# Triangular inverse of the delta rule: 64x64 halves as whole matrices, or as 32x32 blocks in compact 32-column matrices with four array tiles

## The chip, the cores and the metric

One core of one Trainium2 chip. The core has TensorE (PE, with its weight loads shown apart as PEld), VectorE (DVE), ScalarE (ACT), GpSimd (POOL) and SyncE (SP). The metric is the device time of one execution of the whole program, in microseconds. The kernel before has a median of 1248.56 us over 3 runs (1245.83 to 1252.12). For this kernel, what a measurement can tell from no change is about 0.5%, some 6 us.

## The reference

One layer of an encoder: a conditioning product, an input projection, a token mixer with two groups of heads (bidirectional gated DeltaNet, 8 heads of 64, and neighbourhood attention), an output projection, and a hierarchical mixture of experts. Everything is float32. The change touches only the DeltaNet part, which works in chunks of 64 tokens, 8 chunks, in both directions:

```python
m = where(strict, einsum("bhnid,bhnjd->bhnij", k_beta, k) * decay, 0.0)      # 64x64, strictly lower
t_inv = triangular_solve(m + eye, eye, left_side=True, lower=True, unit_diagonal=True)
u = einsum("bhnij,bhnje->bhnie", t_inv, v * beta[..., None])
w = einsum("bhnij,bhnjd->bhnid", t_inv, k_beta * exp(g_cum)[..., None])
...
v_new = u_c - w_c @ state;  o_c = q_c @ state + a_c @ v_new
state = state * exp(gl_c) + k_c.T @ v_new                                      # chunk after chunk
```

For each chunk, head and direction a 64x64 unit triangular matrix is inverted: 8 x 8 x 2 = 128 inverses.

## The kernel before

The program is six stages, one after another, each with a barrier behind it: `project`, `attend`, `delta`, `route`, `experts`, `finish`. The change is in `delta` and in the constants it uses.

`delta` puts the forward direction on partitions 0 to 63 and the backward direction on partitions 64 to 127. A chunk of 8 heads is a 128 x (8 x 64) tile. Two streams run against each other: the even stream handles chunks 0, 2, 4, 6 and the odd one chunks 1, 3, 5, 7, each with four PSUM banks and its own buffers (the even stream's lie in the tensor `lower`, the odd one's in `upper`). So there are four passes (`ITS = 4`), each with one even and one odd chunk: three in a hardware loop (`pe.Fori(0, ITS - 1)` and the same on the other engines), the last written out behind it.

The inverse is built by doubling. `first_join` on DVE (L1206 to L1213) makes `u`, the inverse with 2x2 blocks, in two operations. `invert` with n = 0 on PE transposes it (`t`), and ACT copies it out (L1136). Then five joins, from blocks of 2 to blocks of 64, each of three sets of products: x = M t (PE, copied with its sign turned by ACT at L1139), then tt = u x (not in the last join) and uu = x u (PE), whose wanted blocks DVE writes into `t` and `u` with a mask, COPY_PREDICATED at L1239 and L1242. Each set goes through `per_direction`, whose matmul is L958:

```python
def per_direction(bank, left, right):
    pe.sem_inc(s_turnpe, 1)
    for h in range(NH):
        for d, rows in enumerate(HALVES):
            mm = pe.matmul(bank[rows, h * CH:(h + 1) * CH], left[rows, h, :], right(rows, h, d), start=True, stop=True)
    return mm
```

These are 16 products of 64x64 by 64x64, on two tiles of the array. In the trace a float32 product of this kind is two pairs of records (weight load and matmul). The same helper makes the products behind the inverse: `weights` and `queries`, and `increment` of the state. `new_values` is L1038, `outputs` L1055, which uses all four 64x64 tiles of the array, `decays` L971, `scores` L984, `on_partitions` L995.

The order on PE is written out by hand in `steps`: for n from 0 to INV + SKEW (11 + 3), step n of the even stream and step n - 3 of the odd one, with the odd stream's decays, scores and transposes in between, then the tail (`new_values`, `weights`, `increment`, `queries`, `outputs` of the two streams, and the next chunk's scores). ACT and DVE have lists in the same order. All four engines wait for each other by semaphores alone.

Of the kernel before, what the change touches and what calls it, by code (L numbers as in the profile page):

```python
# [47 lines left out]
NQ = P // SL  # L48
LEVELS = 6


# [10 lines left out]
def constants():  # L62
# [17 lines left out]
    for s in range(LEVELS):  # L80
        b = 2 ** s
        pair = (r // (2 * b)) == (j // (2 * b))

        f = pair & ((j // b) % 2 == 1) & ((r // b) % 2 == 0)
        g = pair & ((j // b) % 2 == 0) & ((r // b) % 2 == 1)
        levels.append(np.where(half[:, None] == 0, f, g))
        if 1 <= s < LEVELS - 1:
            levelst.append(np.where(half[:, None] == 0, g, f))
    out["levels"] = np.stack(levels, 1).reshape(P, LEVELS * CH)
    out["levelst"] = np.stack(levelst, 1).reshape(P, (LEVELS - 2) * CH)  # L90

# [19 lines left out]
for _k, _w in (("ident", P), ("fold", CH), ("after", P), ("upto", P), ("uptoc", CH), ("halves", P),  # L111
               ("levels", LEVELS * CH), ("levelst", (LEVELS - 2) * CH), ("window", 3 * WC), ("slots", T), ("experts", NE), 
               ("before", P), ("ones", P), ("tiles", T // SL - 1)):
    CONST[_k] = (_at, _w)
    _at += _w
# [555 lines left out]
def attend(k):  # L671
# [157 lines left out]
D_MA = D_TOKENS + 3 * FC * P  # L829
D_U, D_T, D_X, D_KG, D_KT, D_QG, D_QT, D_W, D_V, D_NEW, D_G, D_BETA, D_E, D_OLD = (  # L830
    D_MA + 2 * HW + i * HW for i in range(14))
D_END = D_OLD + HW
D_ODD = SPLIT
assert D_END <= SPLIT and D_ODD + D_END <= M_QKV
HALVES = (slice(0, CH), slice(CH, P))
JOINS = LEVELS - 1
START = 1

INV = 1 + 2 * JOINS
SKEW = 3


def delta(k):
# [8 lines left out]
    zT = k.view(M_Z, FC, T)  # L854
    ident, uptoc, fold, levels, levelst = (k.const(n) for n in ("ident", "uptoc", "fold", "levels", "levelst"))
    egc, etail, elast = k.misc(STEPS * NH), k.misc(STEPS * NH), k.misc(STEPS * NH)
# [3 lines left out]
    class Stream:  # L860


        def __init__(self, s):
            def buf(at, *shape):
                return k.view(s * D_ODD + at, *shape)
            self.tokens = buf(D_TOKENS, 3, FC, 2 * CH)
            self.ma = buf(D_MA, NH, 2, CH)
            (self.u, self.t, self.x, self.kg, self.kt, self.qg, self.qt, self.w, self.v, self.new, self.g, self.beta,
             self.e, self.old) = (buf(at, NH, CH) for at in (
                 D_U, D_T, D_X, D_KG, D_KT, D_QG, D_QT, D_W, D_V, D_NEW, D_G, D_BETA, D_E, D_OLD))  # L870
            self.next = k.view((1 - s) * D_ODD + D_OLD, NH, HD)
            self.banks = k.banks[4 * s:4 * s + 4]
            names = ("g", "beta", "tokens", "decay", "score", "exp", "em", "ma", "tok", "v", "kg", "qg", "u0", "t0",
                     "t0out", "x", "xout", "tt", "tjoin", "uu", "ujoin", "w", "wout", "q", "qout", "new", "newout",
                     "o", "oout", "ds", "scaled", "state")
            self.s = {n: k.sem(f"s_{n}{s}") for n in names}
# [15 lines left out]
    def by_head(bank):  # L892
        return bank[:, :].rearrange("p (h j) -> p h j", j=CH)

    with nc.Block() as block:
# [48 lines left out]
        def _(pe):  # L944
# [43 lines left out]
            def on_partitions(st, it, i):  # L988
# [8 lines left out]
                mm.then_inc(st.s["tok"], 1)  # L997

            def invert(st, it, n):
                s, b = st.s, st.banks  # L1000
                if n == 0:
                    pe.wait_ge(s["u0"], it * 2 + 2)
                    per_direction(b[2], st.u, unit).then_inc(s["t0"], 1)
                    return
                j = (n - 1) // 2
                if n % 2:
                    if j == 0:
                        pe.wait_ge(s["t0out"], it + 1)
                    else:
                        pe.wait_ge(s["tjoin"], it * (JOINS - 1) + j)  # L1010
                    per_direction(b[0], st.ma[:, :, 1, :], of(st.t)).then_inc(s["x"], 1)
                    return
                pe.wait_ge(s["xout"], it * JOINS + j + 1)
                if j == 0:
                    pe.wait_ge(s["qg"], it + 1)
                else:
                    pe.wait_ge(s["ujoin"], it * JOINS + j)
                if j < JOINS - 1:
                    per_direction(b[2], st.u, of(st.x)).then_inc(s["tt"], 1)
                per_direction(b[1], st.x, of(st.u)).then_inc(s["uu"], 1)  # L1020

            def weights(st, it):
                pe.wait_ge(st.s["ujoin"], it * JOINS + JOINS)
                pe.wait_ge(st.s["kg"], it * 2 + 2)
                per_direction(st.banks[0], st.kg, of(st.u)).then_inc(st.s["w"], 1)
# [75 lines left out]
        def _(act):  # L1101
# [31 lines left out]
            def invert(st, it, n):  # L1133
                if n == 0:
                    act.wait_ge(st.s["t0"], it + 1)
                    act.activation(flat(st.t), st.banks[2][:, :], ACT.Copy).then_inc(st.s["t0out"], 1)  # L1136
                elif n % 2:
                    act.wait_ge(st.s["x"], it * JOINS + (n + 1) // 2)
                    act.activation(flat(st.x), st.banks[0][:, :], ACT.Copy, scale=-1.0).then_inc(st.s["xout"], 1)  # L1139

# [42 lines left out]
        def _(dve):  # L1183
# [22 lines left out]
            def first_join(n, it):  # L1206
                st = streams[n]
                s = st.s
                dve.wait_ge(s["ma"], it * 2 + 2 + START)
                mask = levels[:, 0:CH].unsqueeze(1).to_broadcast([P, NH, CH])  # L1210
                dve.scalar_tensor_tensor(st.u, st.ma[:, :, 1, :], -1.0, mask, ALU.mult, ALU.mult).then_inc(s["u0"], 1)
                dve.wait_ge(s["u0"], it * 2 + 1)
                dve.tensor_tensor(st.u, st.u, fold.unsqueeze(1).to_broadcast([P, NH, CH]), ALU.add).then_inc(s["u0"], 1)  # L1213

# [14 lines left out]
            def join(n, it, j):  # L1229
# [3 lines left out]
                def mask(of, at):  # L1233
                    return of[:, at * CH:(at + 1) * CH].bitcast(U32).unsqueeze(1).to_broadcast([P, NH, CH])

                if j < JOINS - 1:
                    dve.wait_ge(s["tt"], it * (JOINS - 1) + j + 1)
                    dve.sem_inc(s_turn, 1)
                    dve.copy_predicated(st.t, mask(levelst, j), by_head(st.banks[2])).then_inc(s["tjoin"], 1)  # L1239
                dve.wait_ge(s["uu"], it * JOINS + j + 1)  # L1240
                dve.sem_inc(s_turn, 1)
                dve.copy_predicated(st.u, mask(levels, j + 1), by_head(st.banks[1])).then_inc(s["ujoin"], 1)  # L1242

# [22 lines left out]
            def steps(it, last):  # L1266
# [8 lines left out]
                for j in range(2, JOINS):  # L1275
                    join(0, it, j)
                    join(1, it, j - 1)
                join(1, it, JOINS - 1)
                state(0, it)
                outputs(0, it)  # L1280
# [5 lines left out]
                outputs(1, it)  # L1286

            scores(0, 0)
            first_join(0, 0)
# [814 lines left out]
```

## Time and profile before

| | |
|---|---|
| median of 3 runs | 1248.56 us (1245.83 to 1252.12) |
| profiled execution, its own time | 1248.62 us |
| its span in the trace | 1246.8 us |
| mean granted TensorE clock | 0.899 of 2.4 GHz |
| PE, PEld busy | 962.8 us (77%), 616.9 us (49%) |
| DVE, ACT, POOL busy | 442.5 us (35%), 282.0 us (23%), 147.3 us (12%) |

The span is what the profiler saw between the first and the last instruction; 1.8 us of the execution's time lie around it. Busy shares are means over stages with different limits, so the sections below go by the stretch of `delta`, which runs from about 305 to 538 us. Records of PE name the tensor they write and read: `bank<-lower` is the even stream, `bank<-upper` the odd one. A row of the order of time gives the start, the length up to the last one's end, and in brackets the idle time before it and what ended it; "issue" means that the engine waited for nothing that the profile shows. A row of busy time by stretch gives the stretch, its length, the busy time of PE, PEld, DVE, ACT and POOL with their instructions in brackets, then the granted clock (1.00 is 2.4 GHz), the DMA share and GB/s. Queue q8 is named "instruction": it carries no data of the kernel but its program.

### The profile page before, as it was taken

The numbers are of one execution on the slowest core, as the hardware profiler recorded it, in microseconds if no ns is written. First come the engines' busy times: TensorE is split into PE (matmuls) and PEld (weight loads), VectorE is DVE, ScalarE is ACT, GpSimd is POOL, SyncE is SP. The second block draws the span as 40 slices with busy tenths as digits, with TensorE's granted clock in tenths as the row PEclk, the third lists the DMA queues.
The fourth block names the chain that finished last, engine by engine and source line by source line (L and its number), as shares of the span: only waits on it lengthen the run. The fifth ranks groups of instructions, "written<-read, shape, count | busy, mean of one in ns | idle before, by whom it ended". The sixth has DMA issues, their size and how long they took to land. (4 is left out here: it accounts for less than half of the span.)

```text
span 1246.8 us, 32084 instructions
## 1 busy us (share of the span) xinstructions
PE 962.8 (77%) x13664; PEld 616.9 (49%) x13665; DVE 442.5 (35%) x841; ACT 282.0 (23%) x545; POOL 147.3 (12%) x102
## 2 busy tenths in 40 slices
PE   3799999768979799999948667888989856665460
PEld 0577775634868698954434323444545422322220
DVE  1789627785635355423652100111111110000005
ACT  3222211157212122211122211222222211111113
POOL 0434432151211130010000000000000000000004
PEclk9899999988999999988979977899999988777775
DMA  9743463002000000073059999986888999999945
GB/s 351 279 154 136 145 222 139 17 1 73 4 4 4 4 3 4 4 286 119 1 213 364 399 381 366 379 305 226 311 324 306 396 380 364 368 380 368 381 174 202
DMA packets 115866, 266.21 MB, mean 214 GB/s; under 512 B 4424, under 2 KB 10568, under 8 KB 115528
## 3 DMA queue, kind: packets, MB, share of 16 engines
q1 hardware_dynamic: 108560, 254.74, 55.2%
q10 hardware_dynamic: 6072, 6.03, 1.4%
q0 software_dynamic: 1152, 4.19, 1.0%
q8 instruction: 70, 1.15, 0.4%
q14 instruction: 12, 0.10, 0.0%
HBM read 256.83 MB, written 8.13 MB: 213 GB/s over the span
## 5 line engine op out<-in xcount | busy, mean ns | idle before, releaser
L1862 PE MATMUL bank<-upper 128*32 128x256 f32 x1984 | 134.4, 431 | 74.4 <-DMA upper<-in_w_up 70.8
L379 PE MATMUL bank<-parts 128*128 128x512 f32 x672 | 160.7, 398 | 7.7 <-ACT upper L474 7.7
L379 PEld LDWEIGHTS bank<-parts 128*128 128x128 f32 x672 | 126.6, 190 | 40.9 <-ACT upper L474 7.9
L1862 PEld LDWEIGHTS bank<-upper 128*32 128x32 f32 x1984 | 70.0, 124 | 137.0 <-issue 98.8
L1912 ACT ACT_TABLE_LOAD x46 | 59.0, 1283 | 249.5 <-issue 249.5
L1845 PE MATMUL bank<-upper 128*32 128x256 f32 x1504 | 102.1, 391 | 11.7 <-DVE upper L1946 7.2
L1862 PE MATMUL bank<-lower,upper 128*32 128x256 f32 x960 | 66.3, 438 | 42.4 <-DMA lower<-in_w_up 38.2
L1949 DVE TENSOR_TENSOR upper<-upper,bank 128x128 f32<-128x128 f32 x46 | 13.2, 287 | 229.4 <-ACT upper L1912 229.4
L353 POOL TENSOR_TENSOR parts<-upper,parts 128x1024 fp32r<-128x1024 f32 x28 | 70.4, 2516 | 150.1 <-DVE parts L544 150.1
L958 PE MATMUL bank<-upper 64*64 64x64 f32 x2304 | 80.5, 219 | 4.2 <-ACT upper L1139 3.1
L958 PEld LDWEIGHTS bank<-upper 64*64 64x64 f32 x2304 | 74.6, 135 | 5.7 <-issue 4.7
L1982 POOL DMA_INDIRECT lower<-rows,upper x8 | 7.7, 965 | 567.4 <-PEq L1977 565.2
L958 PE MATMUL bank<-lower 64*64 64x64 f32 x2048 | 70.2, 219 | 1.5 <-issue 0.7
L1862 PEld LDWEIGHTS bank<-lower,upper 128*32 128x32 f32 x960 | 34.4, 125 | 73.7 <-issue 58.7
L1478 PE MATMUL bank<-upper 128*128 128x512 f32 x128 | 65.8, 668 | 4.1 <-DVE upper L1646 2.0
L958 PEld LDWEIGHTS bank<-lower 64*64 64x64 f32 x2048 | 65.5, 135 | 3.3 <-issue 3.0
L1845 PEld LDWEIGHTS bank<-upper 128*32 128x32 f32 x1504 | 42.8, 111 | 46.8 <-DVE upper L1946 13.6
L1879 PE MATMUL bank<-lower,upper 128*32 128x256 f32 x928 | 62.1, 384 | 0.0
L1952 DVE COPY upper<-bank 128x256 f32<-128x256 f32 x46 | 19.5, 424 | 117.4 <-PE bank L1852 117.4
L593 DVE SCALAR_TENSOR_TENSOR upper<-upper 128x512 f32<-128x512 f32 x48 | 60.2, 1255 | 1.7
L366 PE MATMUL bank<-upper 128*32 128x512 f32 x192 | 29.4, 750 | 21.1 <-DMA upper<-in_w_ada 21.1
L1478 PEld LDWEIGHTS bank<-upper 128*128 128x128 f32 x128 | 26.5, 216 | 36.0 <-issue 33.7
(295 smaller groups left out, 1113.4 us busy)
## 6 DMA issues: line engine op xcount, KB each, us to landing
lower<-in_w_down SPq DMA_DIRECT2D x22, 2048.0 KB, 20.6
upper<-in_w_up SPq DMA_DIRECT2D x21, 2048.0 KB, 23.8
upper<-in_w_gate SPq DMA_DIRECT2D x21, 2048.0 KB, 19.8
upper<-in_w_ada SPq DMA_DIRECT2D x12, 2048.0 KB, 12.0
lower<-in_w_gate SPq DMA_DIRECT2D x11, 2048.0 KB, 19.6
lower<-in_w_up SPq DMA_DIRECT2D x11, 2048.0 KB, 23.9
upper<-in_w_down SPq DMA_DIRECT2D x10, 2048.0 KB, 20.9
upper<-in_w_in SPq DMA_DIRECT2D x7, 2048.0 KB, 12.0
```

The costliest lines, as they stand in the source:

```text
L353: pool.tensor_tensor(w_low[f % 4], weights_of(f), w_high[f % 4], ALU.subtract).then_inc(k.s_split, 1)
L366: mm = pe.matmul(psA[a % 2][32 * j:32 * (j + 1), :], condpad[:, c, :], w[:, c, :], start=(c < 4), stop=(c >= 4))
L379: mm = pe.matmul(out, left, right[:, c, :], start=(c == 0 and i == 0), stop=(c == KC - 1 and i == 2))
L593: ins = dve.scalar_tensor_tensor(dst, src[:, t:t + T], w, dst, ALU.mult, ALU.add)
L958: mm = pe.matmul(bank[rows, h * CH:(h + 1) * CH], left[rows, h, :], right(rows, h, d), start=True, stop=True)
L1478: mm = pe.matmul(psY[t % 2][i][:, :], mixT[:, part * FC + c, t * P:(t + 1) * P], w_out[part][:, c, i * 512:(i + 1) * 512], start=(part == ...
L1845: mm = pe.matmul(psX[strip, 0:XQ], sel[:, t, :], h2[:, t, q * XQ:(q + 1) * XQ], start=(t == 0), stop=(t == TT - 1))
L1862: mm = pe.matmul(psGU[strip, 0:2 * HQ], xT[:, c % (XQ // P), c // (XQ // P), :], gate_up[j][:, :, c, q * HQ:(q + 1) * HQ], start=(c == 0), ...
L1879: mm = pe.matmul(psY[strip, 0:XQ], heT[:, c, :], down[j][:, c, q * XQ:(q + 1) * XQ], start=(c == 0), stop=(c == DE // P - 1))
L1912: act.activation(silu, psGU[:, 0:HQ], ACT.Silu).then_inc(s_silu, 1)
L1949: dve.tensor_tensor(he, silu, psGU[:, HQ:2 * HQ], ALU.mult).then_inc(s_he, 1)
L1952: dve.tensor_copy(xT.rearrange("p a b c -> p (a b c)"), psXT[:, 0:KC * SL]).then_inc(s_xTout, 1)
```

## The change

The inverse up to blocks of 32 is kept compactly: instead of a 64-column matrix for each half, a 32-column matrix for each quarter of the partitions (`QUADS`), which holds that quarter's own diagonal 32x32 block. `blocks` (in the place of `u`), `t` and `x` are 128 x (8 x 32). Each set of products goes through the new `per_block`: 32 products of 32x32 by 32x32, on the four diagonal 32x32 tiles of the array, with an explicit tile position. There are four joins instead of five (`JOINS = LEVELS - 2`), and tt is made in all four. The last level, from 32 to 64, is two sets of 16 products (`across`), each on the off-diagonal tiles, for one block a head and direction. Then ACT copies the four quarters of `blocks` into the 64-column `u` (semaphore `whole`), and DVE the off-diagonal blocks (`last_join`); `weights` waits for both. The zero blocks of `u` are set once, by a memset of DVE. `first_join` is four operations of 32 partitions and one addition. The masks in the constants shrink to 32 columns, and a constant `own` (four unit matrices of 32) is added.

```diff
-JOINS = LEVELS - 1
+QUADS = tuple(slice(q * QR, (q + 1) * QR) for q in range(4))
+JOINS = LEVELS - 2
-INV = 1 + 2 * JOINS
+INV = 1 + 2 * JOINS + 2
...
+            def per_block(bank, left, right):
+                pe.sem_inc(s_turnpe, 1)
+                for h in range(NH):
+                    for q, rows in enumerate(QUADS):
+                        mm = pe.matmul(bank[rows, h * QR:(h + 1) * QR], left(rows, h, q), right(rows, h, q),
+                                       start=True, stop=True, tile_position=(q * QR, q * QR))
+                return mm
...
             def invert(st, it, n):
                 if n == 0:
-                    pe.wait_ge(s["u0"], it * 2 + 2)
-                    per_direction(b[2], st.u, unit).then_inc(s["t0"], 1)
+                    pe.wait_ge(s["u0"], it * 5 + 5)
+                    per_block(b[2], block(st.blocks), block_unit).then_inc(s["t0"], 1)
+                    return
+                if n > 2 * JOINS:
+                    across(st, it, n)
                     return
...
-                    per_direction(b[0], st.ma[:, :, 1, :], of(st.t)).then_inc(s["x"], 1)
+                    per_block(b[0], lambda rows, h, q: st.ma[rows, h, 1, half_of(q)],
+                              block(st.t)).then_inc(s["x"], 1)
...
-                if j < JOINS - 1:
-                    per_direction(b[2], st.u, of(st.x)).then_inc(s["tt"], 1)
-                per_direction(b[1], st.x, of(st.u)).then_inc(s["uu"], 1)
+                per_block(b[2], block(st.blocks), block(st.x)).then_inc(s["tt"], 1)
+                per_block(b[1], block(st.x), block(st.blocks)).then_inc(s["uu"], 1)
+            def across(st, it, n):
+                s, b = st.s, st.banks
+                if n == INV - 2:
+                    pe.wait_ge(s["tjoin"], it * JOINS + JOINS)
+                else:
+                    pe.wait_ge(s["xout"], it * (JOINS + 1) + JOINS + 1)
+                    pe.wait_ge(s["ujoin"], it * JOINS + JOINS)
+                pe.sem_inc(s_turnpe, 1)
+                for h in range(NH):
+                    for early, late in ORDER:
+                        c = slice(h * QR, (h + 1) * QR)
+                        if n == INV - 2:
+                            rows = QUADS[early]
+                            mm = pe.matmul(b[0][QUADS[late], c], st.ma[rows, h, 1, half_of(late)], st.t[rows, h, :],
+                                           start=True, stop=True, tile_position=(early * QR, late * QR))
+                        else:
+                            rows = QUADS[late]
+                            mm = pe.matmul(b[2][QUADS[early], c], st.x[rows, h, :], st.blocks[rows, h, :],
+                                           start=True, stop=True, tile_position=(late * QR, early * QR))
+                mm.then_inc(s["side" if n == INV - 2 else "across"], 1)
...
             def weights(st, it):
-                pe.wait_ge(st.s["ujoin"], it * JOINS + JOINS)
+                pe.wait_ge(st.s["acrossout"], it * 2 + 2)
+                pe.wait_ge(st.s["whole"], it * 4 + 4)
...
             def invert(st, it, n):                                  # ScalarE
+                elif n == INV - 2:
+                    act.wait_ge(st.s["side"], it + 1)
+                    for _, late in ORDER:
+                        rows = QUADS[late]
+                        ins = act.activation(flat(st.x[rows]), st.banks[0][rows, 0:NH * QR], ACT.Copy, scale=-1.0)
+                    ins.then_inc(st.s["xout"], 1)
...
+                elif n == INV - 1:
+                    act.wait_ge(st.s["ujoin"], it * JOINS + JOINS)
+                    act.wait_ge(st.s["new"], it + START)
+                    for q, rows in enumerate(QUADS):
+                        act.activation(st.u[rows, :, half_of(q)], st.blocks[rows], ACT.Copy).then_inc(st.s["whole"], 1)
...
-                dve.scalar_tensor_tensor(st.u, st.ma[:, :, 1, :], -1.0, mask, ALU.mult, ALU.mult).then_inc(s["u0"], 1)
+                for q, rows in enumerate(QUADS):
+                    mask = levels[rows, 0:QR].unsqueeze(1).to_broadcast([QR, NH, QR])
+                    dve.scalar_tensor_tensor(st.blocks[rows], st.ma[rows, :, 1, half_of(q)], -1.0, mask, ALU.mult,
+                                             ALU.mult).then_inc(s["u0"], 1)
...
+            def last_join(n, it):
+                st = streams[n]
+                dve.wait_ge(st.s["across"], it + 1)
+                dve.wait_ge(st.s["uzero"], 1)
+                for early, late in ORDER:
+                    rows = QUADS[early]
+                    dve.tensor_copy(st.u[rows, :, half_of(late)], by_block(st.banks[2])[rows]).then_inc(st.s["acrossout"], 1)
```

## Rows read from the trace of the kernel before

**Rows 1.** Busy time by stretch: pass two and pass four of `delta`.

```profile
369.30:429.90 60.60, 51.68 (x1502) 47.13 (x1503) 28.03 (x42) 13.11 (x22) 7.87 (x8) 0.94 0.02 4
...
488.00:538.00 50.00, 45.42 (x1444) 42.95 (x1440) 25.24 (x43) 13.05 (x23) 0.41 (x1) 1.00 0.02 5
```

**Rows 2.** Costliest groups, 310 to 545 us: count, busy us, mean ns, idle before.

```profile
L958 PE MATMUL bank<-upper 64*64 64x64 f32 x2304 | 80.5, 219 | 4.2 <-ACT upper L1139 3.1 <-ACT upper L1151 0.8
...
L958 PE MATMUL bank<-lower 64*64 64x64 f32 x2048 | 70.2, 219 | 1.5 <-issue 0.7 <-DVE lower L1239 0.4
```

**Rows 3.** Order of time on PE, 386 to 393 us: start, length, records.

```profile
387.83 2.08 PE L958 MATMUL bank<-upper 64*64 64x64 f32 x64
...
389.72 2.06 PE L958 MATMUL bank<-lower 64*64 64x64 f32 x64
```

**Rows 4.** Busy time by stretch, pass two: a dense stretch, then from stall to stall.

```profile
380.40:409.60 29.20, 28.10 (x920) 27.55 (x915) 15.24 (x23) 6.57 (x11) 2.54 (x3) 1.00 0.01 4
...
372.15:396.10 23.95, 23.41 (x625) 21.04 (x625) 13.19 (x20) 5.95 (x10) 3.77 (x4) 0.91 0.01 3
...
396.10:412.96 16.86, 15.66 (x504) 15.25 (x504) 6.96 (x10) 3.58 (x6) 0.00 (x0) 1.00 0.01 4
...
412.96:417.69 4.73, 3.61 (x126) 3.47 (x125) 0.69 (x1) 1.79 (x3) 0.00 (x0) 1.00 0.02 3
```

**Rows 5.** DMA of 380.4 to 409.6 us: rate in 40 slices of 0.73 us, and queue.

```profile
GB/s 22 0 0 0 0 0 22 0 0 0 0 0 22 0 0 0 0 0 22 0 0 0 0 22 0 0 0 0 22 0 0 0 0 0 0 22 0 0 0 0
...
q8 instruction: 7, 0.11, 1.5%
```

**Rows 6.** Order of time on PE in pass two: where it stood for "issue".

```profile
369.35 0.39 PE L958 MATMUL bank<-upper,lower 64*64 64x64 f32 x3 [3.37 <-issue]
...
372.17 1.76 PE L958 MATMUL bank<-upper,lower 64*64 64x64 f32 x29 [2.44 <-issue]
...
396.11 1.90 PE L958 MATMUL bank<-lower 64*64 64x64 f32 x58 [0.16 <-issue]
...
412.97 0.27 PE L1038 MATMUL bank<-lower 64*64 64x64 f32 x2 [0.36 <-issue]
...
417.70 0.80 PE L1055 MATMUL bank<-lower 64*64 64x64 f32 x36 [1.12 <-issue]
```

**Rows 7.** DMA rate in 40 slices of 0.2 us: 366 to 374, 392 to 400, 412 to 420 us.

```profile
GB/s 0 0 0 82 0 0 0 0 0 0 0 0 0 0 0 0 0 0 82 0 0 0 0 0 0 0 0 0 0 0 0 0 0 0 0 0 0 0 0 0
...
GB/s 0 0 0 0 0 0 0 0 0 82 0 0 0 0 0 0 0 0 0 0 0 0 0 0 0 0 0 82 0 0 0 0 0 0 0 0 0 0 0 0
...
GB/s 0 0 0 0 0 0 0 0 0 0 0 0 0 0 82 0 0 0 0 0 0 0 0 0 0 0 0 0 0 0 0 0 0 0 0 0 82 0 0 0
```

**Rows 8.** `outputs` on four tiles, in order of time, and a product with 32-column streams.

```profile
364.83 1.16 PE L1055 MATMUL bank<-upper 64*64 64x64 f32 x64
...
L444 PE MATMUL bank<-upper 32*64 32x32 f32 x32 | 1.1, 219 | 0.0
```

**Rows 9.** Groups of DVE and ACT with 512 and with 256 columns.

```profile
L1242 DVE COPY_PREDICATED lower<-upper,bank 128x512 f32<-128x512 uint32 x20 | 14.6, 729 | 3.0 <-PE bank L958 3.0
...
L1139 ACT ACTIVATE lower<-bank 128x512 f32<-128x512 f32 x20 | 11.9, 597 | 27.0 <-PE bank L958 27.0
...
L1952 DVE COPY upper<-bank 128x256 f32<-128x256 f32 x46 | 19.5, 424 | 117.4 <-PE bank L1852 117.4
...
L1918 ACT ACTIVATE upper<-bank 128x256 f32<-128x256 f32 x46 | 17.6, 383 | 15.2 <-PE bank L1845 15.2
```

**Rows 10.** Busy time and granted clock around the loop's jump.

```profile
362.00:375.00 13.00, 6.95 (x142) 5.49 (x139) 5.40 (x9) 1.19 (x2) 3.06 (x3) 0.79 0.02 5
...
382.00:391.00 9.00, 8.89 (x300) 8.92 (x302) 5.62 (x9) 2.39 (x4) 0.94 (x1) 1.00 0.02 4
```

**Rows 11.** DMA of 310 to 545 us, the instruction queue: packets, MB, share.

```profile
q8 instruction: 52, 0.85, 1.5%
```

**Rows 12.** Who waited for whom, 310 to 545 us: total us, times, longest.

```profile
PE bank L958 <- issue: 12.9, 8, 3.4
```

More of the change, by code:

```diff
@@ L85, in constants @@
         g = pair & ((j // b) % 2 == 0) & ((r // b) % 2 == 1)
[L86 to L90, printed above, removed]
+        if s < LEVELS - 1:
+            own = (i % CH // QR)[:, None] * QR + np.arange(QR)[None, :]
+            levels.append(np.take_along_axis(np.where(half[:, None] == 0, f, g), own, 1))
+            if s >= 1:
+                levelst.append(np.take_along_axis(np.where(half[:, None] == 0, g, f), own, 1))
+    out["levels"] = np.stack(levels, 1).reshape(P, (LEVELS - 1) * QR)
+    out["levelst"] = np.stack(levelst, 1).reshape(P, (LEVELS - 2) * QR)
+    out["own"] = np.concatenate([np.eye(QR)] * 4)
     q = i % WIN
@@ L111 @@
 for _k, _w in (("ident", P), ("fold", CH), ("after", P), ("upto", P), ("uptoc", CH), ("halves", P),
-               ("levels", LEVELS * CH), ("levelst", (LEVELS - 2) * CH), ("window", 3 * WC), ("slots", T), ("experts", NE),
+               ("levels", (LEVELS - 1) * QR), ("levelst", (LEVELS - 2) * QR), ("own", QR), ("window", 3 * WC), ("slots", T), ("experts", NE),
                ("before", P), ("ones", P), ("tiles", T // SL - 1)):
@@ L829 @@
 D_MA = D_TOKENS + 3 * FC * P
-D_U, D_T, D_X, D_KG, D_KT, D_QG, D_QT, D_W, D_V, D_NEW, D_G, D_BETA, D_E, D_OLD = (
-    D_MA + 2 * HW + i * HW for i in range(14))
-D_END = D_OLD + HW
+D_U, D_KG, D_KT, D_QG, D_QT, D_W, D_V, D_NEW, D_G, D_BETA, D_E, D_OLD = (D_MA + 2 * HW + i * HW for i in range(12))
+D_BLOCKS, D_T, D_X = (D_OLD + HW + i * NH * QR for i in range(3))
+D_END = D_X + NH * QR
 D_ODD = SPLIT
@@ L854, in delta @@
     zT = k.view(M_Z, FC, T)
-    ident, uptoc, fold, levels, levelst = (k.const(n) for n in ("ident", "uptoc", "fold", "levels", "levelst"))
+    ident, uptoc, unit_own, levels, levelst = (k.const(n) for n in ("ident", "uptoc", "own", "levels", "levelst"))
     egc, etail, elast = k.misc(STEPS * NH), k.misc(STEPS * NH), k.misc(STEPS * NH)
@@ L867, in __init__ @@
             self.ma = buf(D_MA, NH, 2, CH)
-            (self.u, self.t, self.x, self.kg, self.kt, self.qg, self.qt, self.w, self.v, self.new, self.g, self.beta,
+            (self.u, self.kg, self.kt, self.qg, self.qt, self.w, self.v, self.new, self.g, self.beta,
              self.e, self.old) = (buf(at, NH, CH) for at in (
-                 D_U, D_T, D_X, D_KG, D_KT, D_QG, D_QT, D_W, D_V, D_NEW, D_G, D_BETA, D_E, D_OLD))
+                 D_U, D_KG, D_KT, D_QG, D_QT, D_W, D_V, D_NEW, D_G, D_BETA, D_E, D_OLD))
+            self.blocks, self.t, self.x = (buf(at, NH, QR) for at in (D_BLOCKS, D_T, D_X))
             self.next = k.view((1 - s) * D_ODD + D_OLD, NH, HD)
@@ L873, in __init__ @@
             names = ("g", "beta", "tokens", "decay", "score", "exp", "em", "ma", "tok", "v", "kg", "qg", "u0", "t0",
-                     "t0out", "x", "xout", "tt", "tjoin", "uu", "ujoin", "w", "wout", "q", "qout", "new", "newout",
+                     "t0out", "x", "xout", "tt", "tjoin", "uu", "ujoin", "side", "across", "acrossout", "uzero", "whole", "w", "wout", "q", "qout", "new", "newout",
                      "o", "oout", "ds", "scaled", "state")
@@ L893, in by_head, with by_block, half_of @@
         return bank[:, :].rearrange("p (h j) -> p h j", j=CH)
+    def by_block(bank):
+        return bank[:, 0:NH * QR].rearrange("p (h j) -> p h j", j=QR)
+    ORDER = ((0, 1), (3, 2))
+    def half_of(q):
+        return slice(q % 2 * QR, (q % 2 + 1) * QR)
     with nc.Block() as block:
@@ L997, in on_partitions, with block, block_unit @@
                 mm.then_inc(st.s["tok"], 1)
+            def per_block(bank, left, right):
[5 more added lines that the diff above has]
+                return mm
+            def block(buf):
+                return lambda rows, h, q: buf[rows, h, :]
+            def block_unit(rows, h, q):
+                return ident[rows, q * QR:(q + 1) * QR]
             def invert(st, it, n):
@@ L1286, in steps @@
                 outputs(1, it)
+            for st in streams:
+                dve.memset(flat(st.u), 0.0).then_inc(st.s["uzero"], 1)
             scores(0, 0)
```

28 lines of the change are left out of this document (15 added, 13 removed).

## The prediction

> **What bounds the kernel now.** I read the groups by line first: the page's costliest rows that the diff touches are the matmuls of L958, two groups of 2304 and 2048 records with 80.5 and 70.2 us busy and hardly any idle time before them [rows 2]. Then the busy time by stretch: pass two of `delta` takes 60.6 us with PE busy 51.7, DVE 28.0, ACT 13.1; the written-out pass four 50.0 us with PE 45.4 [rows 1]. So PE bounds the stage, not DVE, ACT or the chain between them. Then the order of time: a set of L958 is 32 records, two sets (64 records) take 2.08 us to the last one's end, and the next begins 1.89 us after the first [rows 3]. That is 29.5 ns a pair of weight load and matmul, 0.94 us a set, 14.8 ns an instruction.
>
> What releases PE is the second question, since this change makes its instructions smaller and more. The view of DMA shows a queue that has nothing to do with data: seven "instruction" packets in 29.2 us, 0.11 MB, so 16 KB each [rows 5]. In the same stretch PE and PEld ran 920 + 915 records [rows 4], 262 for each packet. PE's program doesn't stay on the core in `delta`: it comes in while it runs, about 256 instructions a packet. Now the stalls put down to "issue" [rows 6]. PE restarts at 372.17, 396.11, 412.97 and 417.70 us. Between these restarts lie 1250, 1008 and 251 records [rows 4], which with a few semaphore instructions each are 5, 4 and 1 times 256. So PE stalls exactly where a new packet begins. And the packets before the restarts at 369.35, 372.17, 396.11 and 417.70 start at 366.6, 369.6, 393.8 and 414.8 us (slices of 0.2 us) [rows 7]: a restart comes 2.1 to 2.9 us behind the start of its packet, 2.5 in the mean. That is the trace's price of a packet: the instructions are usable 2.5 us after its transfer starts.
>
> When is the next one asked for? After the restart at 396.11 the next packet starts at 397.4 to 397.6, after 417.70 at 419.2 to 419.4: 1.3 to 1.7 us later, so only when part of the current one has been issued. At the loop's jump, where PE had next to nothing left of its packet, the next starts 0.3 us after the restart at 369.35 [rows 6, 7]. So there is a fixed part near 0.3 us, and 1.0 to 1.4 us is PE getting part way through the packet at its present pace. One packet then takes 2.5 + 0.3 + that part: about 4.0 us as things stand, against 256 x 14.8 ns = 3.8 us for the array. The two are nearly level; the dense stretch ran at 29.2 us / 1835 = 15.9 ns an instruction [rows 4].
>
> The Trainium skill says otherwise (Runtime: NRT & Kernel Launch, section Instruction fetch mechanics): "The cost of crossing a 16 KiB boundary is one DMA tail-bump, mostly hidden." By that rule the supply would never bind, and the time would be that of the first rival below. The trace disagrees where the array is quick: 1.12 us of PE idle at 417.70.
>
> **The change, part by part.** Instructions on PE. A set before is 16 products, 32 pairs (two sets are 64 records [rows 3]). A set of `per_block` is 32 products. A product of 32x32 is still two pairs: L444 issues 16 products and shows 32 records [rows 8]. So 64 pairs a set. Per stream and pass, before: 1 + 5 + 4 + 5 = 15 sets x 32 = 480 pairs. After: 1 + 4 + 4 + 4 = 13 sets x 64 = 832, and the last level 2 x 32 = 64: 896 pairs. For both streams 1920 instructions become 3584 a pass; all others stay (some 1080).
>
> The array. With four tiles `outputs` did 64 pairs in 1.16 us to the last one's end, some 0.94 between first and last start [rows 8]. A set of 64 pairs on four tiles of 32 therefore costs at most what the old set cost, 0.94 us; if the shorter streams count fully, about half, 0.5 us. Neither rate can be sustained if the supply is limited: 64 pairs are half a packet, so two sets are a packet, 1.0 to 1.9 us of array work against 3 us or more of supply. That is why the array's gain is not in my sum.
>
> The sum. Supply of one packet after the change: 2.5 us from start to use, 0.3 fixed, and the part-way time, which shrinks. Right after a stall 36 pairs came in 0.80 us to the last end, 0.58 between starts, 8.1 ns an instruction or better at L1055 [rows 6]; the 1.0 to 1.4 us at 14.8 ns (68 to 95 instructions) becomes some 0.6. Together 3.4 us. From below: at the jump two packets followed each other by 3.0 us while PE had nothing to do but wait [rows 7]; nothing there could have slowed it. From above: the present 4.0. Then:
> - before: 1920 x 15.9 ns = 30.5 us a pass;
> - after: 3584 / 256 = 14.0 packets x 3.4 = 47.6 us; 42.0 at 3.0; 56.0 at 4.0;
> - difference +17.1 us a pass (+11.5 to +25.5), four passes: +68 us (+46 to +102).
>
> The rest, small and mostly under this cover. DVE's joins fall from 9 x 0.73 to 8 + 2 operations of 256 columns at 0.42 [rows 9], ACT's copies of 512 columns at 0.60 become 256 at 0.38; with the two of `side` and the four of `whole` ACT has 11 x 0.38 = 4.2 us a chunk where it had 6 x 0.60 = 3.6. `first_join` is five operations at about 0.42, 2.1 us, for two of 512 columns, which I put at the join's 0.73, 1.5 us. DVE has 28 and ACT 13 busy of 60.6 us [rows 1], and their work for one stream runs while PE gets the other's instructions (half a packet, 1.7 us), so I cost them at nothing; without that cover they would be +0.6 us (first_join) and up to +1.5 (`whole` before `weights`, four copies) a chunk, at most +18 us in all; the shorter joins give -0.3 a level, at most -10. The last level's chain (side, two copies, across, two copies, 0.4 + 0.8 + 0.4 + 0.8 with the hops) is about that of the old fifth join. The memset is once, 1 us, at the start. The semaphore waits added (`across`, `acrossout`, `whole`, `uzero`) have behind them on PE `weights` and then `new_values`, which wait for instructions longer. The loop's jump stays: 3.4 + 2.4 us idle for "issue" between pass one and two [rows 6], and once more between two and three.
>
> The clock. It was granted at 1.2 GHz around the jump's idle stretches (mean 0.79 there) and at 2.4 GHz in the dense one behind [rows 10]. After the change PE works 1 to 2 us and waits 1.5 to 2.4 in each packet, so parts of the stage may run at 1.2 GHz. The sets of 32 would hide it; the 1080 others a pass, at 14.8 ns, could double at worst (+16 us a pass). I take nothing and leave it in the upper end.
>
> The profiled execution took 1248.62 us for a span of 1246.8, equal to the median of the runs (1248.56). 1248.6 + 68 = 1317 us.
>
> **The rivals.**
> - Supply never binds; packets come as fast as they are asked for. For it: in most of `delta` PE runs at the array's rate, with stalls of 0.16 and 0.36 us at two packets [rows 6]; against it: the 1.12 us at 417.70, and the 3.0 us of the idle jump. If the array also gains from the shorter streams (0.5 us a set), a level of both streams costs 6 x 0.5 = 3.0 us for 5.6, held by the chain x, copy 0.38, tt and uu, join 0.42, hops of 0.2: 3.1 us. That saves 2.5 a level, 10 in four levels, and some 1 on the last: 11 x 4 = 44, so 1205 us. It decides from a packet time below 256 x 8.5 = 2.2 us: faster than before.
> - Supply doesn't bind, but the array needs 0.94 us for 64 pairs as in `outputs`. Then 13 + 1 sets stand for 15, -0.94 a chunk, 8 chunks: 1241 to 1248 us. The Trainium skill (TensorEngine Tiling (Array Packing), section Instruction Overhead) has a rule of that kind, that a matmul with one column takes as long as one with 60; the L444 row, 32-column streams with a mean of 219 ns like 64-column ones, agrees as far as latency goes.
> - The four tiles don't run side by side, so that the change doesn't do what it says. At 29.5 ns a pair for two tiles, 3584 x 14.8 = 53 us a pass, +22.5: 1339 us, slower for another reason and with PE busy all the time.
>
> **How the numbers follow.** Forecast 0.68 (its own range 1292 to 1350), tiles in line 0.10, both slower; supply free with a gain of the array 0.15; supply free without a gain 0.07, most of it within 0.5% of before. 0.5% is what a measurement tells from no change. So slower 0.79, same 0.05, faster 0.16. The range reaches from the second rival's 1245, since leaving out the first rival and the tails is 2 in 10, to 1350, the forecast at 4.0 us a packet.
>
> **What would show it.** In the profile after: instruction packets in `delta` up from 52 [rows 11] by about 26, at 3.0 to 3.8 us from one to the next throughout; idle time of PE for "issue" at each packet, some 1.5 us, where L958's in all of `delta` was 12.9 us [rows 12]; sets of L958's successor at 8 ns or less an instruction inside a packet; DVE and ACT busy less than before and waiting for PE; nothing changed behind `delta`. Wrong if packets follow each other by 2.2 us or less, or if PE's busy time covers the stage.

## The result, and the profile after

The changed kernel takes 1324.12 us (median of 4 runs, 1321.7 to 1324.7); the kernel before, in the runs made beside it, 1249.88 us (1245.83 to 1252.12). The ratio is 1.0594 with an interval of 1.0562 to 1.0626: 74 us slower, where 68 were forecast (1317 us, 7 too low). The profiled execution took 1321.7 us for a span of 1319.9. The page of the kernel after opens with

```profile
span 1319.9 us, 38812 instructions
...
PE 957.1 (73%) x16992; PEld 610.6 (46%) x16993; DVE 435.6 (33%) x875; ACT 288.0 (22%) x585; POOL 148.1 (11%) x102
```

PE is busy 957 us where it was 963: the 74 us are not work of the array. Busy time by stretch (columns as in [rows 1]), the four passes of `delta`, first in the kernel before, then in the kernel after. Both are cut at the same events: each pass starts with the first product of its set for n = 0, and the last ends with the last product of `outputs`.

```profile
313.20:369.35 56.15, 49.67 (x1501) 45.82 (x1501) 29.52 (x43) 13.11 (x22) 10.75 (x11) 1.00 0.02 4
369.35:429.87 60.52, 51.65 (x1501) 47.07 (x1501) 28.03 (x42) 13.11 (x22) 7.87 (x8) 0.94 0.02 4
429.87:487.39 57.52, 51.94 (x1501) 47.34 (x1501) 25.81 (x39) 13.11 (x22) 9.83 (x8) 0.94 0.01 4
487.39:534.87 47.48, 44.94 (x1462) 42.91 (x1454) 24.35 (x38) 11.93 (x20) 0.00 (x0) 1.00 0.02 4
...
312.84:387.33 74.49, 49.99 (x2333) 44.20 (x2334) 27.36 (x51) 14.62 (x32) 10.87 (x11) 0.66 0.02 5
387.33:465.46 78.13, 50.90 (x2332) 44.90 (x2333) 26.05 (x50) 14.61 (x32) 8.25 (x8) 0.65 0.02 4
465.46:539.67 74.21, 51.14 (x2332) 45.12 (x2332) 22.90 (x46) 14.61 (x32) 10.06 (x8) 0.65 0.02 4
539.67:609.25 69.58, 46.82 (x2293) 42.60 (x2286) 21.42 (x44) 13.41 (x30) 0.00 (x0) 0.66 0.02 4
```

The four passes take 296.4 us for 221.7, so they grew by 74.7 us: by 18.3, 17.6, 16.7 and 22.1. (The stretch of pass four in [rows 1] starts 0.6 us after this event and ends 3.1 us behind the last `outputs`.) From there to the end of the span the kernel after takes 710.7 us and the kernel before 711.9. So the whole difference lies in `delta`. In pass two PE is busy 50.9 us where it was 51.7, with some 4665 records for 3002: it now stands for 27 us, 9 before. Who waited for whom, kernel after, 310 to 612 us (total us, times, longest), against [rows 12]:

```profile
PE bank L1020 <- issue: 79.5, 46, 4.4
PE bank L1070 <- issue: 5.1, 3, 2.0
```

Order of time on PE in the kernel after, where only compact sets run; the lines that follow a stall (start, length, in brackets the idle time before):

```profile
416.50 0.92 PE L1020 MATMUL bank<-lower 32*32 32x32 f32 x52 [1.73 <-issue]
...
420.13 0.97 PE L1020 MATMUL bank<-lower 32*32 32x32 f32 x56 [1.68 <-issue]
...
423.68 1.00 PE L1020 MATMUL bank<-upper 32*32 32x32 f32 x57 [1.62 <-issue]
...
427.35 1.01 PE L1020 MATMUL bank<-lower 32*32 32x32 f32 x58 [1.71 <-issue]
...
431.02 0.80 PE L1070 MATMUL bank<-lower 32*32 32x32 f32 x22 [1.69 <-issue]
```

The busy time from restart to restart, same kernel:

```profile
416.49:420.12 3.63, 1.96 (x127) 1.82 (x126) 0.44 (x1) 0.38 (x1) 0.00 (x0) 0.50 0.02 5
420.12:423.67 3.55, 1.92 (x127) 1.79 (x127) 0.44 (x1) 0.38 (x1) 0.00 (x0) 0.50 0.02 5
423.67:427.34 3.67, 1.96 (x126) 1.83 (x127) 0.88 (x2) 0.00 (x0) 0.00 (x0) 0.50 0.02 4
427.34:431.01 3.67, 1.98 (x127) 1.85 (x126) 0.44 (x1) 0.38 (x1) 0.00 (x0) 0.50 0.02 4
```

And its DMA rate in 40 slices of 0.2 us, 416 to 424 us, then the instruction queue from 310 to 612 us:

```profile
GB/s 0 0 0 0 0 0 0 0 82 0 0 0 0 0 0 0 0 0 0 0 0 0 0 0 0 0 82 0 0 0 0 0 0 0 0 0 0 0 0 0
...
q8 instruction: 79, 1.29, 1.8%
```

Read the three together. Between two restarts lie 253 or 254 records, which with the two or three semaphore and register instructions among them are the 256 of a packet; PE issues them in 1.9 us and then stands for 1.6 to 1.7. The packets start at 417.7 and 421.3 us, 1.2 us after the restarts at 416.50 and 420.13, and are usable 2.4 us later, at 420.13 and 423.68. Four intervals are 14.52 us: 3.63 a packet. The queue brought 79 packets for 52 [rows 11].

DVE and ACT did get their shorter operations. Groups by line, kernel after, 310 to 612 us:

```profile
L1281 DVE SCALAR_TENSOR_TENSOR upper<-upper 32x256 f32<-32x256 f32 x16 | 7.3, 455 | 0.5
L1310 DVE COPY_PREDICATED upper<-upper,bank 128x256 f32<-128x256 uint32 x16 | 7.1, 442 | 64.7 <-PE bank L1020 64.7
...
L1202 ACT ACTIVATE upper<-bank 128x256 f32<-128x256 f32 x16 | 6.1, 383 | 96.4 <-PE bank L1020 96.4
...
L1284 DVE TENSOR_TENSOR upper<-upper 128x256 f32<-128x256 f32 x4 | 3.2, 802 | 0.1
```

A join is 0.44 us for 0.73, a copy 0.38 for 0.60 [rows 9], and both stood for PE (64.7 and 96.4 us of idle time).

### The profile page after: what moved, and what is told of

The parts are those of the page before. It is cut to its first block and busy times, and to the rows that moved or that the text cites. A ratio compares the mean times of both kernels' runs of the same rounds, so it can differ in the third digit from the quotient of the medians.

```text
span 1319.9 us, 38812 instructions
## 1 busy us (share of the span) xinstructions
PE 957.1 (73%) x16992; PEld 610.6 (46%) x16993; DVE 435.6 (33%) x875; ACT 288.0 (22%) x585; POOL 148.1 (11%) x102
## 5 line engine op out<-in xcount | busy, mean ns | idle before, releaser
L1020 PE MATMUL bank<-upper 32*32 32x32 f32 x3328 | 58.8, 235 | 36.4 <-issue 34.2
L1020 PE MATMUL bank<-lower 32*32 32x32 f32 x3072 | 49.2, 223 | 34.4 <-issue 31.9
L1020 PEld LDWEIGHTS bank<-upper 32*32 32x32 f32 x3328 | 52.3, 149 | 39.7 <-issue 39.7
L1561 PE MATMUL bank<-upper 128*128 128x512 f32 x128 | 60.3, 620 | 4.1 <-PEq L168 2.1
L1020 PEld LDWEIGHTS bank<-lower 32*32 32x32 f32 x3072 | 43.2, 135 | 39.2 <-issue 38.8
L1995 ACT ACTIVATE upper<-bank 128x128 f32<-128x128 f32 x46 | 12.7, 277 | 142.5 <-PE bank L1945 142.1
L370 PE MATMUL bank<-upper 128*32 128x512 f32 x192 | 26.6, 686 | 21.3 <-DMA upper<-in_w_ada 21.3
```

What stands on the lines that cost most here:

```text
L370: mm = pe.matmul(psA[a % 2][32 * j:32 * (j + 1), :], condpad[:, c, :], w[:, c, :], start=(c < 4), stop=(c >= 4))
L1020: mm = pe.matmul(bank[rows, h * QR:(h + 1) * QR], left(rows, h, q), right(rows, h, q), start=True, stop=True, tile_position=(q * QR, q * QR))
L1561: mm = pe.matmul(psY[t % 2][i][:, :], mixT[:, part * FC + c, t * P:(t + 1) * P], w_out[part][:, c, i * 512:(i + 1) * 512], start=(part == ...
L1995: act.activation(silu, psGU[:, 0:HQ], ACT.Silu).then_inc(s_silu, 1)
```

## The experiments

The theory: the time is the number of PE's instruction packets in `delta` times about 3.6 us wherever the array is quicker than that. The rivals were the array itself (more products, or its low clock of 0.65), the chain through DVE and ACT, and the loop's jump. Each run has its ratio to the kernel before in runs made beside it (medians 1246.7 to 1247.0 us).

**Double the array's work, with and without new instructions.** `twice_code` issues each compact set twice, written out; `twice_loop` twice from the same instructions.

```diff
 per_block, twice_code
-                for h in range(NH):
+                for h in (*range(NH), *range(NH)):
 per_block, twice_loop (waits for t0, x, tt, uu count double)
+                with pe.Fori(0, 2) as _twice:
+                    for h in range(NH): ...
+                    mm.then_inc(done, 1)
```

> The changed kernel, in which every set of per_block is issued twice by written-out code: the same 3328 executed instructions a pass more as in the version with the hardware loop, but fetched too. Theory: 13 packets more a pass x 3.6 us = +47 us, four passes +187 us: 1511 us, with some 52 packets more in delta (131). Rival (the supply is not what counts, only the array or the chain): the same time as the hardware loop's version, whatever that is.

> The changed kernel, in which every set of per_block (26 a pass) is issued twice by a hardware loop of two rounds over the same 128 instructions; the second round writes the same values again. PE executes 3328 instructions a pass more, but its program is hardly longer. Theory (the supply of the program binds, 3.6 us for 256 instructions, whatever is executed): the second round runs inside the wait for the next packet. A set needs 1.8 us of supply; the array needs 128 pairs x 13.3 ns = 1.7 us at the low clock, less at the high one. Time 1324 to 1345 us (a branch a set, 26 x 0.1 us a pass, included), instruction packets in delta about 79 as now. Rival (each executed instruction costs some 14 ns on PE, through array or issue): 3328 x 14 ns x 4 passes = +186 us, 1510 us.

Measured: `twice_code` 1508.23 us, ratio 1.2083 (1.2031 to 1.2135); `twice_loop` 1368.32, ratio 1.0989 (1.0918 to 1.1060). The written-out one adds 104 sets of 128 instructions, 52 packets (131 for 79 in the trace), and 184 us: 3.54 us each. Its order of time on PE:

```profile
499.56 1.93 PE L1020 MATMUL bank<-upper 32*32 32x32 f32 x128 [1.46 <-issue]
503.22 1.00 PE L1020 MATMUL bank<-upper 32*32 32x32 f32 x57 [1.74 <-issue]
```

The loop does the same products for 140 us less. A stretch with nothing but doubled sets, two pieces of it (each two doubled sets), then its order of time on PE:

```profile
421.70:441.00 19.30, 16.08 (x1024) 14.15 (x1024) 3.39 (x7) 0.93 (x3) 0.00 (x0) 0.64 0.01 3
421.75:425.54 3.79, 3.11 (x257) 2.72 (x258) 0.51 (x2) 0.12 (x1) 0.00 (x0) 1.00 0.02 4
431.20:436.00 4.80, 4.55 (x256) 3.95 (x256) 0.44 (x1) 0.30 (x1) 0.00 (x0) 0.50 0.01 3
...
421.75 1.61 PE L1021 MATMUL bank<-lower 32*32 32x32 f32 x128 [0.32 <-issue]
423.58 1.73 PE L1021 MATMUL bank<-lower 32*32 32x32 f32 x128 [0.22 <-issue]
...
427.67 1.08 PE L1021 MATMUL bank<-upper 32*32 32x32 f32 x64 [1.39 <-issue]
```

In 19.3 us PE ran 2048 records while four instruction packets came: 512 a packet, and in all of `delta` the queue brought 79 packets, as many as in the kernel after. A row of 128 is a doubled set, both rounds, with no idle time between them; gaps of 0.2 to 0.3 us lie between one doubled set and the next. Of the stalls at each packet, 1.6 to 1.7 us long in the kernel after, one of 1.4 us is left in this stretch. This is the experiment that separates supply from work: the same work from fewer fetched instructions is 140 us quicker. But my figure for `twice_loop` was at most 1345, and it missed by 23 us. I had taken it that two doubled sets would hide under a packet's 3.6 us, at 13.3 ns a pair even at 1.2 GHz. They take 3.8 us at 2.4 GHz and 4.8 at 1.2, where a pair costs 17.8 ns (4.55 us for 256). So here the array is the bound again, most of all where the clock is low.

**Double what the array streams, with the same instructions.** `wide` lets each product of a set stream 64 columns (the head's own 32 and the next's, which the next product writes over). It does so for seven of the eight heads, and in 24 of the 26 sets a pass; those of n = 0 stay as they are.

```diff
-                        mm = pe.matmul(bank[rows, h * QR:(h + 1) * QR], left(rows, h, q), right(rows, h, q), ...
+                        mm = pe.matmul(bank[rows, h * QR:(h + 2) * QR], left(rows, h, q), buf[rows, h:h + 2, :], ...
```

> The changed kernel with 64 columns streamed instead of 32 in the products whose right side is t, x or blocks (each product also computes the next head's columns, which that head's own product then overwrites): the same number of instructions, twice the stream of the array. Theory (supply): no change within 0.5%, 1318 to 1330 us, PE's busy time up; if the busier PE is granted 2.4 GHz again, the other sets gain and it may be up to 1% faster (1311). Rival (the array's time for small products is what made the change slower): up by 0.5 to 0.85 us a set, 24 sets a pass, +48 to +80 us, 1372 to 1404 us.

Measured: 1316.62 us, ratio 1.0577 (1.0531 to 1.0624): not slower. Busy time by stretch in `wide`: one packet, then 45 us of pass two:

```profile
417.16:420.69 3.53, 1.88 (x127) 1.72 (x128) 0.44 (x1) 0.38 (x1) 0.00 (x0) 1.00 0.02 5
...
412.00:457.00 45.00, 34.08 (x1445) 31.00 (x1444) 13.57 (x28) 11.12 (x24) 1.91 (x3) 0.89 0.02 4
```

The granted clock is 2.4 GHz in that packet (1.00) where the kernel after had 1.2 (0.50), and the packet takes 3.53 us for 3.63. So neither the columns nor the level of the clock set the packet's time: in both traces PE issues a packet in 1.9 us and waits for the next. PE stands just as long at each packet here (1.65 us) as in the kernel after, and yet the clock is 2.4 GHz; so the standing alone doesn't explain why it was low there, and these runs don't show what does.

**Double the joins on DVE.** `joins_twice` issues each masked copy twice.

```diff
+                dve.copy_predicated(st.t, mask(levelst, j), by_block(st.banks[2])).then_inc(s["dup"], 1)
+                dve.wait_ge(s["dup"], it * (2 * JOINS) + 2 * j + 1)
                 dve.copy_predicated(st.t, mask(levelst, j), by_block(st.banks[2])).then_inc(s["tjoin"], 1)
 (and the same for st.blocks)
```

> The changed kernel, in which VectorE does each of its eight masked copies a chunk twice, the second behind the first: 64 operations of about 0.42 us and as many waits more in delta, +30 us of VectorE. Theory (PE waits for its program, VectorE's work lies beside it): within 0.5% of the changed kernel, 1318 to 1331 us. Rival (the chain through VectorE sets the pace): +0.5 us for each join in series, 4 to 8 a chunk, +16 to +30 us, 1340 to 1354 us.

Measured: 1322.81 us, ratio 1.0595 (1.0563 to 1.0626), against 1.0594. Pass two of `joins_twice`, from event to event:

```profile
388.70:467.80 79.10, 50.77 (x2333) 44.85 (x2334) 32.78 (x66) 14.62 (x32) 8.15 (x8) 0.65 0.02 4
```

DVE is busy 32.8 us for 26.1, and the pass takes 79.1 us for 78.1, while the whole program is no slower. The chain through DVE is covered.

**Fewer instructions.** `after_turn` makes `t` by a transpose of 32x32 blocks on DVE (the compact matrices are just such blocks), so that PE's set of n = 0 and the four tt sets go: 5 sets x 128 instructions x 2 streams = 1280 a pass.

```diff
-                    per_block(b[2], block(st.blocks), block_unit).then_inc(s["t0"], 1)
-                per_block(b[2], block(st.blocks), block(st.x)).then_inc(s["tt"], 1)
+                dve.transpose(flat(st.t), flat(st.blocks)).then_inc(s["tjoin"], 1)
 (and one behind first_join for t0out; ACT's copy of t goes)
```

> The changed kernel, in which t, the transpose of the 32x32 blocks, is made by VectorE (its own 32x32 transpose of blocks into t) instead of by TensorE: the set for n = 0, its copy on ScalarE and the four tt sets go, 5 of 13 block sets a chunk. PE has 5 x 64 x 2 x 2 = 1280 instructions a pass less. Theory (supply of the program at 3.5 to 3.6 us for 256): 5 packets a pass less, -17.8 us a pass, -71 us: 1253 us (1245 to 1262), 20 packets less in delta. Rival (the chain x, copy, uu, join sets the pace once the level is shorter): the transpose behind each join lengthens it, and less than half of the 71 us comes, over 1285 us.

Measured: 1260.37 us, ratio 1.0102 (1.0069 to 1.0135). It was expected at 1245 to 1262. In `delta`, which here ends at 548.5 us, the queue brought 59 packets where it brought 79, and 64 us are gone: 3.2 us a packet. Who waited for whom in `after_turn`, 310 to 612 us:

```profile
PE bank L1020 <- issue: 30.0, 22, 2.4
PE bank L1020 <- DVE lower L1308: 11.2, 10, 4.2
```

Fifty us of stalls for "issue" went at this line (79.5 before the edit), and 11 us of waiting for DVE's transpose came.

**The loop's jump.** `after_flat` and `before_flat` write the three looped passes out on PE.

```diff
-            with pe.Fori(0, ITS - 1) as it:
+            for it in range(ITS - 1):
                 steps(it, last=False)
```

> The changed kernel with PE's loop over three passes written out (no jump back in PE's program; the other engines keep their loops). Theory: the two jumps cost PE the time in which no next packet is under way, 4.4 + 2.7 us idle for issue each; without them the packets follow each other at 3.6 us, so 4 to 7 us a jump are saved: 1310 to 1316 us. Rival (the idle time at the jump is a wait for other engines, DVE's first_join and the state): no change, 1324 us.

> The kernel before with PE's loop over three passes written out (the other engines keep theirs). Theory: the two jumps of PE cost 3.4 + 2.5 us idle each, in which no packet of the program was under way in time; written out, they go: -8 to -12 us, 1237 to 1241 us. Rival (PE would have waited for the other engines in that time): -0 to -4 us. The changed kernel gained 8.6 us by the same edit.

Measured: `after_flat` 1315.51 us, ratio 1.0548 (1.0508 to 1.0588), 8.6 less than the kernel after; `before_flat` 1227.82, ratio 0.9849 (0.9822 to 0.9876), 19 less than the kernel before. The first as expected, the second twice as large. At the jump the kernel after stood longer than before's 3.37 and 2.44 us [rows 6]; its order of time on PE:

```profile
387.33 0.28 PE L1020 MATMUL bank<-upper,lower 32*32 32x32 f32 x3 [4.42 <-issue]
390.10 1.07 PE L1020 MATMUL bank<-upper,lower 32*32 32x32 f32 x61 [2.48 <-issue]
```

What was missed in the kernel before is what follows its jumps. Busy time by stretch, kernel before, behind the first and the second jump:

```profile
369.40:376.20 6.80, 4.37 (x42) 2.61 (x46) 0.00 (x0) 0.74 (x2) 0.08 (x1) 0.50 0.02 5
...
431.00:437.80 6.80, 5.00 (x59) 3.37 (x62) 0.48 (x1) 1.19 (x2) 1.04 (x1) 0.51 0.01 2
```

and in `before_flat` the order of time at the same border of passes, then the busy time of the whole stretch:

```profile
363.29 1.16 PE L1055 MATMUL bank<-upper 64*64 64x64 f32 x64
364.27 1.10 PE L958 MATMUL bank<-upper,lower 64*64 64x64 f32 x32
...
370.51 3.34 PE L958 MATMUL bank<-lower 64*64 64x64 f32 x96
...
310.00:518.00 208.00, 193.70 (x5964) 180.61 (x5963) 110.75 (x169) 53.94 (x91) 28.41 (x27) 1.00 0.02 4
```

The same work in the kernel before ends with this row:

```profile
379.92 2.08 PE L958 MATMUL bank<-lower 64*64 64x64 f32 x64
```

After each jump's idle time the clock is granted at 1.2 GHz (0.50 and 0.51) for 6.8 us; without the jumps it is 2.4 throughout (1.00) and the next pass begins with no gap. From the start of the last `outputs` of a pass to the first x of the next, the kernel before takes 15.1 us at the first jump (364.83 [rows 8] to 379.92) and 15.6 at the second, `before_flat` 7.2 at both borders. That is 16.2 of the 18.9 us. The jumps' idle time is 11.8 us of it (3.37 + 2.44 and 3.34 + 2.64), and the remaining 4.4 come with the low clock behind it; where the last 2.7 us were won isn't shown. In the kernel after, the clock is low in most of `delta` anyway and the supply sets the time, so my reading of its smaller gain, which no run tests, is that a jump costs only its idle time less the usual wait for its packets. The jumps also fetch: written out, `delta` takes 73 packets for 79, and 47 for 52 in the kernel before. The Trainium skill (Runtime: NRT & Kernel Launch, section Instruction fetch mechanics) states that a taken branch out of what is loaded forces a fetch before execution can go on; the 3.4 + 2.4 us and 4.4 + 2.5 us agree, and `twice_loop`, whose branch goes back only 128 instructions, shows no such wait between its two rounds at most sets.

**A better kernel from what was learnt.** If instructions cost time in the kernel before too, DVE's transpose should help there: `before_turn` (the edit of `after_turn` in the kernel before, on 64-column matrices), `before_turn_flat` (with the passes written out as well), `before_first_flat` (written out, and only the transpose of n = 0 on DVE).

> The kernel before, in which t is made by VectorE's 32x32 transpose of u instead of by TensorE: 5 of 15 sets a chunk go (n = 0 and the four tt), 640 instructions of PE a pass less, and the copy of ScalarE for n = 0. The lesson tried: fewer instructions of PE. PE's array and its supply both lose a third of the inverse, 10 sets x 0.94 us a pass; the chain of one stream (x 0.9, copy 0.7, uu 0.9, join 0.9, transpose 0.7, some 4.3 us a level) then binds instead of 5.9 us. Theory: -6 to -9 us a pass, 1211 to 1223 us. Rival (VectorE's transpose is slow, or queues behind its other work): 1240 us or more.

> The kernel before with PE's loop written out and all five transposes a chunk on VectorE. With the tt sets on VectorE a level took 4.85 us by the chain of one stream against 5.7 to 5.9 by PE, and the version with the loop gained 3 us only, since PE's idle moments and the jump brought stretches at 1.2 GHz. Theory (the jump's packets and clock are the same 19 us here): 1243.8 - 19 = 1225 us (1219 to 1230), about level with the written-out loop alone. Rival (without the jump the clock stays up and the chain's gain of 0.9 us a level, 4 levels, 4 passes, comes in full): 1208 to 1216 us.

> The kernel before with PE's loop written out, and only the first transpose (n = 0) moved from TensorE and ScalarE to VectorE's 32x32 transpose; the tt sets stay on TensorE. It takes one set a chunk from PE, 0.94 us x 8 = 7.5 us, and shortens the chain's start (a set and a copy, 1.7 us, against one transpose, 0.7 us); VectorE has 0.7 us more a chunk. Theory (PE's instructions are the bound where no chain is): 1228 less 4 to 8, 1220 to 1224 us. Rival (the other stream's chain holds PE at that point): 1226 to 1229 us, no change against the written-out loop alone.

Measured: `before_turn` 1243.77 us, ratio 0.9974 (0.9957 to 0.9991); `before_turn_flat` 1234.42, ratio 0.9885 (0.9854 to 0.9916); `before_first_flat` 1225.45, ratio 0.9820 (0.9797 to 0.9843). None came in its expected range. Of the expected 24 to 36 us `before_turn` brought 3, which is where its rival had it (1240 us or more). With the passes written out the same transposes cost 5 to 7 instead of nothing, though the two intervals overlap by a little. `before_first_flat` was expected at 1220 to 1224, and its rival, no change against `before_flat`, at 1226 to 1229; it lies between the two. Who waited for whom in `before_turn`, 310 to 545 us, and DVE's order of time in one level:

```profile
PE bank L958 <- DVE lower L1236: 15.3, 14, 1.9
PE bank L958 <- DVE upper L1236: 12.7, 16, 0.8
...
401.33 0.73 DVE L1233 COPY_PREDICATED upper<-upper,bank 128x512 f32<-128x512 uint32 x1 [2.38 <-PE bank L958]
402.10 0.71 DVE L1236 STREAM_TRANSPOSE upper<-upper 128x512 f32<-128x512 f32 x1
402.73 0.69 DVE L1233 COPY_PREDICATED lower<-upper,bank 128x512 f32<-128x512 uint32 x1
...
406.18 0.73 DVE L1233 COPY_PREDICATED upper<-upper,bank 128x512 f32<-128x512 uint32 x1 [2.76 <-PE bank L958]
```

From join to join of one stream are 4.85 us: x 0.94, copy 0.60, uu 0.94, join 0.73, transpose 0.71 and the hops. PE has only four sets of 0.94 in that time and waits for DVE. The 0.71 us transposes stand in the chain where tt had stood beside it. The expectation had this chain, at some 4.3 us a level; it measures 4.85, against 5.7 to 5.9 before, which in 16 levels should still have brought some 14 us. What it lacked was the waits that come with it. In `before_turn_flat`, 310 to 545 us:

```profile
PE bank L958 <- DVE lower L1236: 13.9, 13, 1.8
PE bank L958 <- DVE upper L1236: 12.6, 16, 0.8
PE bank L984 <- DVE upper L1258: 5.1, 3, 1.9
```

These are 32 us of waiting, for some 38 us of sets taken from PE (10 x 0.94 in each pass), and parts of the inverse that ran at 2.4 GHz in `before_flat` now run lower (0.76 in 382.4 to 389.2 us and 0.77 in 426.7 to 433.5). How the loss divides between the two was not tested. `before_first_flat` lies 2 us below `before_flat`, which the intervals don't separate. These two are the best versions: 19 to 21 us faster than the kernel before.

## Why the prediction was right or wrong

- *PE bounds the stage, by its instructions' supply where the array is quick.* Right, and shown by `twice_loop` against `twice_code` (same products, 140 us apart) and by `wide` (other columns and other clock, the same wait at each packet).
- *3584 compact instructions a pass for 1920, 26 more packets.* Right: 79 for 52, 27 more; with the loops written out 73 for 47, just the 26.
- *A packet 3.4 us, of 2.5 + 0.3 + 0.6.* This term was mis-sized. It measures 3.63 in the dense stretch and 3.54 in `twice_code`. Start to use is 2.4 (2.5 forecast). The part from the restart to the next packet's start is 1.2 us, forecast 0.9. I had scaled the instructions that PE issues in that time (68 to 95) by 8.1 ns; the kernel after issues 7.5 ns an instruction (254 in 1.9 us) and still asks only after 1.2 us. Why then and not sooner isn't settled.
- *The sum.* With 3.63 the forecast's own sum is 14 x 3.63 - 30.5 = +20.3 us a pass, +81; the four passes show +74.7. So the rest of the passes is some 6 us shorter than the sum has it, though the two jumps' idle time grew by 1.1 and 0.6 us. Passes one to three grew by 17.5 us in the mean and pass four by 22.1, where the sum has four times the same. Where the 6 us are saved was not tested; that compact sets beside the slower products of 64 find part of their packet already there is my guess. The near hit of 1317 owes something to two errors of opposite sign, and that part of it is luck. (The sum's own bounds, +46 and +102, give 1295 to 1351, not the 1292 to 1350 stated.)
- *The clock at nothing.* In most of each pass it is granted at 1.2 GHz (0.61 or 0.62 over 44 to 50 us of each), against 0.94 to 1.00 by pass before. The price was small in this kernel: `wide`, with 0.89 over the same stretch of pass two and twice the columns, was 7.5 us faster. No run changes the clock alone, so this is its size only roughly. It isn't small where the array is the bound: in `twice_loop` two doubled sets take 4.8 us for 3.8.
- *The small terms at nothing.* Their cost didn't show, since doubled joins cost nothing either, but one size was off: `first_join` is 4 x 0.455 + 0.80 = 2.6 us, not 2.1. That DVE would be less busy held (26.1 us in pass two for 28.0); that ACT would be, did not (14.6 for 13.1): the four copies of `whole` weigh more than the shorter copies save. The prediction's own sum had said so, 4.2 us a chunk for 3.6, and its list of signs went against it.
- *Nothing changed behind `delta`.* Right: behind the last `outputs` both have 6390 matmul records, in 710.7 us after and 711.9 before.
- *The rivals.* Supply free (with or without a gain of the array) would need 2.2 us a packet or less; the trace has 3.6. The rule of the Trainium skill (Runtime: NRT & Kernel Launch, section Instruction fetch mechanics) that the boundary is "mostly hidden" did not hold in these sets: L1020 has 46 stalls for "issue", of 1.7 us in the mean. Tiles in line would have shown PE busy all the time, at 29.5 ns a pair; instead 58 pairs run in 1.01 us, 17 ns a pair, and at 1.2 GHz.

## What to carry to other kernels

Cutting matrix products into smaller ones doubles PE's instructions, and where they are not resident each 256 of them cost about 3.6 us here, whatever the array could do with them; below some 14 ns an instruction the array's speed is no longer the limit. So look for the instruction queue in the DMA view and for stalls on "issue" about every 256 records before making PE's work finer, and repeat resident code rather than write it out. A jump back to code that isn't resident has a price of its own, its idle time and the slower clock behind it: writing three passes out gave 19 us of 1247, and 8.6 of 1324 where the supply was the bound anyway.

## What the runs showed of the hardware that was not expected

- Between a packet of small products at 1.2 GHz and one at 2.4 there was hardly a difference: 127 matmuls in 1.96 us busy at 0.50, in 1.88 at 1.00 (these with 64 columns each).
- A 128-instruction loop body on PE ran again with no idle time shown between the rounds and no further instruction packet (512 records a packet).
- Behind the jump's idle time the clock stood at 0.50 for 6.8 us in the kernel before, both times; that added 4.4 us to the 11.8 us that the two jumps stood idle.
